# A Hyena filter computed ahead of the first dense product, with its spectra in the residual's tiles

## The edit

The filter's layers, taps and spectra move from the attention steps to the head, ahead of the first dense product. Their inputs (`pos_w1`, `pos_z`, `pos_w2`, `pos_w3`, `decay`, and `dft_in` into the third place of the weight ring) are loaded there, between x and the modulation weights; `dft_in` is loaded again before the attention steps, for the spectra of u. x is loaded into the tiles of the modulated x and normed in place; the filter's spectra are copied to the residual's tiles, and x is loaded a second time, into these, after the spectral products. The idle products of the head are gone. The slot loads of the second query slot and of the first key slot wait for the last tap and for the spectra. GpSimd makes the filter's sums ahead of those of u. The spectral products move from the steps 12 and 15 to the steps 9 to 13. The small vector constants of the recurrence (some twenty operations on 128x16) move from the head to the MLP. Cut to its core:

```diff
-        taps_sum = place("taps_sum", [P, 4, T], at=first_at + 4 * 4 * T)
+        k_minus = place("k_minus", [P, 4, T], at=first_at + 4 * 4 * T)
-        decay, dft_in, dft_back = ring_in
+        decay, filter_dft = ring_in[1], ring_in[2]
+        taps_sum, taps_diff = ring_f[:, 1], ring_f[:, 2]
+        dft_in, dft_back = ring_in[1], ring_in[2]
         u_cols, u_spec = ring_f[:, 0], (ring_f[:, 1], ring_f[:, 2])
-        taps_diff = xz[:, 4:8, :]
-
-        hidden1, hidden2 = big[:, 27, 0:256], big[:, 31, 0:256]
+
+        hidden1, hidden2 = big[:, 31, 0:256], big[:, 31, 256:512]
         filter_w = staging
-        k_spec = ([small[:, 6, :], small[:, 7, :], staging[:, 0, :], staging[:, 1, :]], [big[:, 27 + f, :] for f in range(4)])
+        tap_temps = extra[:, 2, :], extra[:, 3, :]
+
+
+        FILTER_USES = [(part, f, odd) for odd in range(2) for f in range(2) for part in range(2)]
+        FILTER_BANKS = (7, 7, 7, 7, 4, 5, 7, 4)
+
+        def k_even(part, f):
+            return h[:, 2 * f + part, :]
+
+        def k_odd(part, f):
+            return h[:, 4 + 2 * f + part, :]
+        k_pair = [[(k_even(part, f), k_minus[:, 2 * f + part, :])[i] for f in range(2) for i in range(2)] for part in range(2)]
...
-        BEHIND = {12: [("product", 0, 1)], 15: [("product", 1, 1), ("times", 0), ("times", 1)]}
+        BEHIND = {9: [("product", 0, 1)], 11: [("product", 1, 1)], 12: [("times", 0)], 13: [("times", 1)]}
...
             load(vec[:], a["vec"], "vec_loaded")
+            load(small[0:33, 6, 0:64], a["pos_w1"], "filter_loaded")
+            load(small[0:33, 7, :], a["pos_z"], "filter_loaded")
+            for r in range(2):
+                load(small[64 * r:64 * r + 64, 6, 64:128], a["pos_w2"], "filter_loaded")
             for half in range(2):
                 k4 = slice(4 * half, 4 * half + 4)
-                load(h[:, k4, :], a["xT"].rearrange("(k p) t -> p k t", p=P)[:, k4, :], "x_loaded%d" % half)
-            for n in range(CTX_ADA_N):
+                load(xz[:, k4, :], a["xT"].rearrange("(k p) t -> p k t", p=P)[:, k4, :], "x_loaded%d" % half)
+            for r in range(2):
+                load(filter_w[64 * r:64 * r + 64], a["pos_w3"].rearrange("p (a n) -> p a n", a=2), "filter_w_loaded")
+            load(decay, a["decay"].rearrange("(k p) t -> p k t", p=P), "decay_loaded")
+            load_first_ada(0)
+            load(filter_dft, a["dft_in"].rearrange("(k p) f -> p k f", p=P), "dft_loaded")
+            for n in range(1, CTX_ADA_N):
                 load_first_ada(n)
             load_slot(mixed[0], 0)
             load(big[:, 0:4, :].rearrange("p a (b t) -> p (a b) t", t=C),
                  a["ctxT"].rearrange("(k p) t -> p k t", p=P), "ctx_loaded")
+            eng.wait_ge(S("tap_read").sem, 8)
             load_slot(mixed[0], 1)
             load(big[:, 28:30, :], a["rope1"].rearrange("b p t -> p b t"), "rope1_loaded")
             load(cond_row[:], a["c_row"], "row_loaded")
             load(big[:, 30, :], a["v_bias"], "rope1_loaded")
+            eng.wait_ge(S("fill_out").sem, fill_at["filter", len(FILTER_USES) - 1])
             load_slot(mixed[1], 0)
             load(ident[:], a["ident"], "ident_loaded")
-            load(causal[:], a["causal"], "causal_loaded")
+            load(causal[:], a["causal"], "ident_loaded")
             load_stage(mixed[1], 1)
             load_stage(mixed[2])
             hy, out1 = mixed[3], mixed[4]
-            for s in range(3):
-                load_slot(hy, s)
-            eng.wait_ge(slot_done.sem, hy.slot0)
-            load(small[0:33, 6, 0:64], a["pos_w1"], "filter_loaded")
-            load(small[0:33, 7, :], a["pos_z"], "filter_loaded")
-            for r in range(2):
-                load(small[64 * r:64 * r + 64, 6, 64:128], a["pos_w2"], "filter_loaded")
-            load_stage(hy, 3)
-            eng.wait_ge(slot_done.sem, hy.slot0 + 4)
-            load(decay, a["decay"].rearrange("(k p) t -> p k t", p=P), "decay_loaded")
+            load_stage(hy)
             eng.wait_ge(slot_done.sem, hy.slot0 + 5)
             load(dft_in, a["dft_in"].rearrange("(k p) f -> p k f", p=P), "dft_loaded")
             eng.wait_ge(slot_done.sem, hy.slot0 + 6)
             load(dft_back, a["dft_back"].rearrange("k p t -> p k t"), "dft_back_loaded")
-            eng.wait_ge(staging_used.sem, out1.staged0)
-            for r in range(2):
-                load(filter_w[64 * r:64 * r + 64], a["pos_w3"].rearrange("p (a n) -> p a n", a=2), "filter_w_loaded")
-            eng.wait_ge(S("taps_used").sem, 4)
             load_slot(out1, 0)
-            eng.wait_ge(S("fill_out").sem, fill_at["k", 1, 1, 1])
+            eng.wait_ge(S("fill_out").sem, fill_at["u", 1, 1, 1])
             load_slot(out1, 1)
+            eng.wait_ge(S("product_ready").sem, 2)
+            for half in range(2):
+                k4 = slice(4 * half, 4 * half + 4)
+                load(h[:, k4, :], a["xT"].rearrange("(k p) t -> p k t", p=P)[:, k4, :], "x_loaded%d" % half)
             eng.wait_ge(S("conv_out").sem, 4)
...
+            def taps(t):
+
+                if t == 0:
+                    eng.wait_ge(L("filter_w_loaded").sem, L("filter_w_loaded").next(me, 2))
+                    eng.wait_ge(S("sines").sem, 2)
+                rows = slice(64 * (t // 2), 64 * (t // 2) + 64)
+                for half in range(2):
+                    if t:
+                        eng.wait_ge(S("tap_read").sem, 2 * t + half - 1)
+                    mm(B(4 + half), hidden2[rows, t % 2 * P:(t % 2 + 1) * P], filter_w[rows, half, :],
+                       start=True, stop=True).then_inc(S("tap_out").sem, 1)
+
+            def filter_spectrum(n):
+
+                part, f, odd = FILTER_USES[n]
+                if n == 0:
+                    eng.wait_ge(L("dft_loaded").sem, L("dft_loaded").next(me))
+                    eng.wait_ge(S("taps_used").sem, 2)
+                if n == 4:
+                    eng.wait_ge(S("taps_used").sem, 4)
+                if 1 <= n <= 3 or n == 7:
+                    eng.wait_ge(S("fill_read").sem, n if n <= 3 else 5)
+                if n == 6:
+                    eng.wait_ge(S("fill_read").sem, 4)
+                src = taps_diff if part else taps_sum
+                at = 256 * part + f * P
+                for t in (2 * odd, 2 * odd + 1):
+                    ins = mm(B(FILTER_BANKS[n]), filter_dft[:, t, at:at + P], src[:, t, :], start=t % 2 == 0, stop=t % 2 == 1)
+                me.count(ins.then_inc(S("fill_out").sem, 1), S("fill_out"))
+
             eng.wait_ge(S("consts_ready").sem, S("consts_ready").next(me))
-            me.count(mm(ps[:, 6, 0:2], ones[0:64, :], lamp[0:64, :], start=True, stop=True).then_inc(S("lam_sums").sem, 1), S("lam_sums"))
+            me.count(mm(ps[:, 6, 0:2], ones[0:64, :], lamp[0:64, :], start=True, stop=True).then_inc(S("small_out").sem, 1), S("small_out"))
+            filter_layer(0)
+            filter_layer(1)
             eng.wait_ge(S("silu_ready").sem, S("silu_ready").next(me))
+            taps(0)
+            first_sum_of(T)
+            taps(1)
             first_ada(0)
-            first_sum_of(T)
-            for n in range(1, CTX_ADA_N):
-                first_ada(n)
-                turn(n - 1)
-                idle_products((0, 10, 7, 0)[n], ps[:, 5, 0:P])
+            filter_spectrum(0)
+            taps(2)
+            filter_spectrum(1)
+            first_ada(1)
+            filter_spectrum(2)
+            turn(0)
+            filter_spectrum(3)
+            taps(3)
+            turn(1)
+            first_ada(2)
+            filter_spectrum(4)
+            filter_spectrum(5)
+            turn(2)
+            first_ada(3)
+            filter_spectrum(6)
             me.count(turn(CTX_ADA_N - 1).then_inc(S("ada_turned").sem, 1), S("ada_turned"))
-            idle_products(14, ps[:, 5, 0:P])
+            filter_spectrum(7)
             slot(mixed[0], 0, xh, xl, next_k)
...
+            layer_read(0)
+            act(warm[:], eps12[:], ACT.Sin)
+            x_in = [xz[:, k, :] for k in range(KD)]
+            loaded = {0: "x_loaded0", 4: "x_loaded1"}
+            first_squares(x_in, T, 0, loaded, range(0, 3))
+            sine(0)
+            layer_read(1)
+            first_squares(x_in, T, 0, loaded, range(3, 5))
+            sine(1)
+            first_squares(x_in, T, 0, loaded, range(5, KD))
             first_scale(T, 6, 1)
-            for n in range(CTX_ADA_N):
-                row_copy(n)
+            row_copy(0)
+            filter_read(0)
+            filter_read(1)
+            row_copy(1)
+            filter_read(2, 3)
+            row_copy(2)
+            filter_read(4, 5)
+            row_copy(3)
             split_hi(0)
+            filter_read(6)
             norm_his([xh[:, k, :] for k in range(KD)], [xz[:, k, :] for k in range(KD)])
+            filter_read(7)
             split_hi(1)
...
+            filter_angle(0)
+            summed(3, T)
+            filter_angle(1)
+            summed(KD, T, 3)
```

(159 more changed lines are left out.)

130 lines of the change are left out of this document (26 added, 104 removed).

## The computation

```python
# x (1, 512, 1024) f32, ctx (1, 256, 1024) f32, HY_WIDTH = 512
def _hyena_filter(seq_len, w1, b1, f1, w2, b2, f2, w3):
    ...                                     # z: (512, 33), cosines and sines of positions
    hdn = jnp.sin(f1 * (z @ w1 + b1))       # 33 -> 64
    hdn = jnp.sin(f2 * (hdn @ w2 + b2))     # 64 -> 64
    h = (hdn @ w3).astype(jnp.float32).reshape(seq_len, 2, HY_WIDTH)
    ...
    h = h * jnp.exp(-t * jnp.abs(deltas)[None, :])[:, None, :]
    return jnp.concatenate([h[:, 0], jnp.zeros((1, HY_WIDTH), jnp.float32), h[:0:-1, 1]], axis=0)

def _long_conv(u, k2, bias):
    l = u.shape[1]
    uf = u.astype(jnp.float32)
    U = jnp.fft.rfft(uf, n=2 * l, axis=1)
    K = jnp.fft.rfft(k2, axis=0)
    y = jnp.fft.irfft(U * K[None], n=2 * l, axis=1)[:, :l]
    return (y + uf * bias.astype(jnp.float32)).astype(u.dtype)

def _hyena(p, conv_w, conv_b, filt, bias):
    p = _short_conv3(p, conv_w, conv_b)
    x0, x1, v = jnp.split(p, 3, axis=-1)
    return x0 * _long_conv(v * x1, filt, bias)

# in the first block
p_lat = a_lat @ mix_w_in[e] + mix_b_in[e]
...
y_lat = jnp.concatenate([att_l, hy_l], axis=-1) @ mix_w_out[e] + mix_b_out[e]
h_lat = h_lat + mod_l[2] * y_lat
```

## Where the time went without the edit

| | |
|---|---|
| time, median of 3 runs | 2500.11 us (2500.08 to 2500.24) |
| profiled execution, span | 2495.9 us |
| TensorE busy | 2433.6 us, 98% of the span |
| VectorE busy | 1708.5 us, 68% |
| ScalarE busy | 991.9 us, 40% |
| GpSimd busy | 164.0 us, 7% |
| chain that ended last | TensorE 80%, VectorE 11%, ScalarE 3%, issue 3%, DMA 2% |
| first dense product starts | 39.64 us |
| product back to positions (line 1093) starts | 356.35 us |

### Profiler output for the unedited kernel

How to read it: one execution, slowest core, us unless ns; L and a number is a source line. 1 busy time by engine, 2 the same in 40 slices (tenths; PEclk the granted TensorE clock), 3 DMA queues, 4 the chain that set the end, 5 groups by cost and what they waited for, 6 DMA issues and landing times.

```text
span 2495.9 us, 28198 instructions
## 1 busy us (share of the span) xinstructions
PE 2433.6 (98%) x11057; PEld 1952.2 (78%) x11057; DVE 1708.5 (68%) x2247; ACT 991.9 (40%) x1332; POOL 164.0 (7%) x236
## 2 busy tenths in 40 slices
PE   7999899999999999999999999999999999999998
PEld 4876368888888888888778788888877787888887
DVE  7985687865658955668987785554699876733334
ACT  4244334522423522333855443122348554421221
POOL 0100240000000000000000000000001000000000
PEclk9999999999999999999999999999999999999999
DMA  8431003555552454553211235554532112223222
GB/s 331 174 115 59 17 30 119 191 182 202 177 208 82 161 182 164 173 174 125 91 62 56 79 107 163 175 185 150 178 120 78 53 47 85 101 78 117 87 89 86
DMA packets 67291, 315.42 MB, mean 126 GB/s; under 512 B 7223, under 2 KB 14775, under 8 KB 45144
## 3 DMA queue, kind: packets, MB, share of 16 engines
q1 hardware_dynamic: 41816, 221.34, 25.6%
q0 software_dynamic: 25344, 92.29, 11.5%
HBM read 311.50 MB, written 2.10 MB: 126 GB/s over the span
## 4 chain that ended last, share of the span: by engine, by line
PE 80%; DVE 11%; ACT 3%; issue 3%; DMA 2%; SPq 0%; POOL 0%; DVEq 0%; ACTq 0%
PE psum L780 22%; PE psum L782 22%; PE psum L781 22%; PE psum L1286 3%; PE psum L1011 2%; PE psum L1271 1%; DVE w_lo L2081 1%; DMA big<-in_ada_first 1%; PE psum L1067 1%; PE psum L1157 1%; PE psum L954 1%; DMA w_raw<-in_w 1%; PE psum L1342 1%; ACT w_hi L1468 1%; DVE cols L2404 1%
## 5 line engine op out<-in xcount | busy, mean ns | idle before, releaser
L2081 DVE TENSOR_TENSOR w_lo<-w_raw,w_hi 128x2048 fp32r<-128x2048 f32 (+1 forms) x192 | 419.0, 2183 | 320.7 <-ACT w_hi L1468 318.2
L780 PE MATMUL psum<-x_hi,w_hi 128*128 128x512 f32 x1568 | 617.0, 393 | 7.4 <-DVE w_lo L2081 5.3
L782 PE MATMUL psum<-x_hi,w_lo 128*128 128x512 f32 x1568 | 610.3, 389 | 0.0
L781 PE MATMUL psum<-x_lo,w_hi 128*128 128x512 f32 x1568 | 610.1, 389 | 0.0
L1468 ACT ACTIVATE w_hi<-w_raw 128x2048 fp32r<-128x2048 f32 (+1 forms) x192 | 350.5, 1825 | 490.2 <-DMA w_raw<-in_w 489.5
L781 PE MATMUL psum<-hidden_lo,w_hi 128*128 128x512 f32 (+1 forms) x971 | 375.4, 387 | 0.0
L780 PEld LDWEIGHTS psum<-x_hi,w_hi 128*128 128x128 f32 x1568 | 294.4, 188 | 73.4 <-DVE w_lo L2081 8.9
L780 PE MATMUL psum<-hidden_hi,w_hi 128*128 128x512 f32 (+1 forms) x907 | 351.2, 387 | 0.0
L782 PE MATMUL psum<-hidden_hi,w_lo 128*128 128x512 f32 (+1 forms) x907 | 350.5, 386 | 0.0
L781 PEld LDWEIGHTS psum<-x_lo,w_hi 128*128 128x128 f32 x1568 | 294.4, 188 | 63.6 <-issue 3.1
L782 PEld LDWEIGHTS psum<-x_hi,w_lo 128*128 128x128 f32 x1568 | 294.3, 188 | 61.3
(11 more groups left out here) (496 smaller groups left out, 3440.8 us busy)
## 6 DMA issues: line engine op xcount, KB each, us to landing
w_raw<-in_w SPq DMA_DIRECT2D x160, 1024.0 KB, 4.9
ada_w<-in_ada POOLq DMA_DIRECT2D x158, 512.0 KB, 3.9
w_raw<-in_w SPq DMA_DIRECT2D x32, 704.0 KB, 4.0
big<-in_ada POOLq DMA_DIRECT2D x18, 512.0 KB, 5.4
big<-in_ada_first SPq DMA_DIRECT2D x8, 1024.0 KB, 13.0
extra<-in_w_uq SPq DMA_DIRECT2D x8, 384.0 KB, 3.2
residual<-in_xT SPq DMA_DIRECT2D x2, 1024.0 KB, 6.8
cond_row<-in_c_row SPq DMA_DIRECT2D x4, 512.0 KB, 4.7
```

Source lines behind the costliest of these rows:

```text
L780: mm(o, w_h, x_h, start=first, stop=False)
L781: mm(o, w_h, x_l, start=False, stop=False)
L782: return mm(o, w_l, x_h, start=False, stop=last)
L2081: v.tensor_tensor(wl[:, r, 0:n], raw[:, r, 0:n], wh[:, r, 0:n].bitcast(f32), ALU.subtract).then_inc(w_split.sem, 1)
```

## Expected

The prediction took the head to end with the modulation weights' transfers and the attention steps to be bounded by TensorE. 2500 less 20 us (attention steps) plus 11 us (head) gave 2491 us, range 2481 to 2503.

## Measured

About level: a run takes 0.4% more time than it did.

The changed kernel took 2509.59 us (median of 5 runs, 2508.78 to 2513.14) against 2500.24 us (median of 5 runs of the kernel before); the ratio is 1.004, with an interval of 1.0027 to 1.0052. It is slower, by 9.35 us. The profiled execution has a span of 2507.2 us against 2495.9.

The account below looks back on a forecast made before the run.

Parts of the forecast that it names:

- The removed work (28 us of TensorE's path): Attention steps: taps 9.5 us, filter spectra 7.8 + 7.7 us and 3.2 us of pauses leave TensorE's path, 28 us.
- almost no pauses: Attention steps before the change: TensorE bounds them and has almost no pauses while the filter's work runs.
- I take 8 us off: 20 us gained: Attention steps: of the 28 us removed, 8 are lost to pauses in steps without fillers; 20 us are gained.
- The pauses carry a clock loss: Attention steps: the clock may dip in the pauses that open without fillers; no size of its own.
- The first dense product at about 51 us, 11 later: Head: moved products fit only partly into TensorE's idle time, so the first dense product starts 11 us later than 39.64.
- The 6 us of transfers: Head: about 2.6 MB loaded ahead of the last modulation weights cost 6 us at the DMA rate.
- The strongest way to the other side: Head costs 20 us (lower clock, late taps), attention steps return only 14: 2506 us; slower by over 0.2% had chance 0.15.
- The second load of x and the moved vector constants: Loading x again behind the spectral products and moving the small constants are both off the path; no cost.

## Afterwards

### Why the prediction was wrong

The prediction was 2491 us, faster, with 20 us gained in the attention steps and 11 us lost in the head. The measured time is 2509.59 us against 2500.24 before. Both terms missed, each by about 10 us, and the main cause of the outcome is the two together. The head lost 19.8 us, because TensorE, which works through its products in order, is now the path there, and nearly all of the moved filter work stands in its queue ahead of the last modulation turn. And the attention steps gave back only 10.1 us, because VectorE's spectral product behind step 9 keeps the next maxima waiting. With VectorE's products alone put back behind the steps 12 and 15 the kernel took 2498.14 us against 2500.55 for the kernel before beside it, a difference within the interval of the ratio (0.9984 to 1.0004), and the attention steps were 23.4 us shorter than before (108.7 against 132.1).

**The removed work (28 us of TensorE's path): right in its work, not in its pauses.** Taps 9.5 us, spectra 15.5 us and some 3 us of pauses were read from the rows of the kernel before. TensorE's busy time in the attention steps fell by 25.1 us in the kernel with late products (116.5 to 91.4). The pauses did not fall: they were 15.7 us before, which is more than the "almost no pauses" of the prediction, and 17.3 in that kernel.

**"I take 8 us off: 20 us gained": the failed step of the attention term.** The prediction reasoned that pauses would open in the steps without fillers and priced them at 8 us, and it counted the earlier place of VectorE's spectral products as a help at the end of the stage. For the missing fillers alone 8 us was too much: with late products some 5 us of the 28 were lost. In the changed kernel 18 were, and 13.3 of them come from the earlier place (122.0 against 108.7 us). Before, a product of six operations stood behind step 12, where TensorE had turns, a last spectrum, scores and idle products in its queue, and waited 0.41 us behind it. Moved to step 9 it runs from 301.31 to 310.2 us, ahead of the maxima, and TensorE waits 11.02 us. Its operations take 1.64 us there instead of 0.69, because GpSimd's products run at the same time; with those left out the wait was 6.67 us, and with VectorE's products late 2.21 us. The other moved product, behind step 11, ran with GpSimd idle beside 5.39 us of queued products of TensorE, and TensorE waited 0.76 us. So an early product does harm where TensorE has nothing queued to cover it, and more so beside GpSimd. The trace of before already had the slow operations, in the same product (GpSimd is busy beside the first line and idle as the second starts):

```profile
324.02 1.64 DVE L2486 TENSOR_TENSOR t<-ring_f,big 128x512 f32<-128x512 f32 x1
...
327.37 0.69 DVE L2489 TENSOR_TENSOR ring_f<-ring_f,big 128x512 f32<-128x512 f32 x1
```

It also had the reads of the maxima as what the exponentials wait for; the prediction used neither. This fits the Trainium skill, GPSIMD Engine Reference, section 1 (Specifications), by which the SBUF interfaces of GpSimd are shared with VectorE, with contention for instructions with two SBUF inputs: the trace agrees, 1.64 against 0.69 us.

**The pauses carry a clock loss: foreseen, not priced by itself.** In the stretch from 300 to 320 us the mean granted clock is 0.57, and the first product behind the pause takes 2.04 us instead of 1.02. The Trainium skill, TensorE: Matmul & The Clock Gate, section "What's actually happening", names the two states, 1.2 GHz when idle and 2.4 GHz when busy; the doubled durations agree.

**"The first dense product at about 51 us, 11 later": the failed step of the head term.** It started at 59.41 us. The prediction added up waits (6 us of transfers, taps behind VectorE's norm) and put most of the moved products into TensorE's idle time. There is not enough of it. Before, TensorE's stretch from the first modulation product to the end of the last turn went from 14.79 to 34.9 us, and all the room in it was 5.8 us: a wait of 1.54 us and these idle products:

```profile
22.62 2.48 PE L867 MATMUL psum<-ones 128*128 128x128 f32 x20
...
27.80 1.81 PE L867 MATMUL psum<-ones 128*128 128x128 f32 x14
```

In the changed kernel TensorE can't start a tap before the second sine, at 16.13 us, and from there to the last turn, at 54.7 us, it works without a pause: 11.3 us of taps, 13.2 us of spectra ahead of that turn, 8.8 us of modulation products, 3.4 us of turns and 2.0 us of row sum, 38.6 us by the pieces of the chain. So 24.5 us of moved work met 5.8 us of room. The stretch begins 1.3 us later and is 18.4 us longer (38.6 against 20.1), and these are the 19.8 us. The terms should have been added as work on one queue. Idle products put into that queue at 45.5 us confirmed it: 9.2 us of them moved the first dense product by 8.8 us.

**The 6 us of transfers: too small, and hidden.** With the transfers alone added to the kernel before, its first dense product moved by 8.5 us (39.64 to 48.11), and the time by 9.5 us. In the changed kernel TensorE is behind by more than that and waits for no modulation weights, so this is not added to the 19.8 us. It suggests that a faster queue alone would bring the first dense product no further than about 48 us; no run tested that.

**The start at the lower clock: a part of the head's loss whose size stays open.** The first two pairs of taps, the row sum and the first modulation product take 12.7 us of the chain; in a run with 52 idle products ahead of them the same four pieces took 1.98, 1.13, 1.98 and 1.90 us, 7.0 in all. So up to 5.7 us are at stake. Neither of two attempts moved the first dense product by more than 0.2 us: 52 idle products let the shorter pieces give back 5.2 us, but had held the queue for 5.3 us themselves (start at 59.50 us), and 20 of them kept the clock up for the first taps only, since the row sum then waited for VectorE (59.22 us).

**The strongest way to the other side came nearest.** It was put at 2506 us, with a head that costs 20 us, by taps at the lower clock and VectorE's late taps, and 14 us back in the attention steps, by their latency. The head's size was met (19.8 us), its cause only in part: the lower clock was there, with at most 5.7 us, but TensorE never waited for VectorE's taps, and the larger part is the queue's own work. The attention steps gave 10.1 us, and what took them under the predicted 20 was the place of VectorE's products. That the forecast of this case is so near the measured time is therefore partly luck.

**The second load of x and the moved vector constants: right, as far as the traces show.** x is loaded again from 348.7 us on; it has landed by 356.8 and is first read at 391.6. The part behind the output product, where both take effect, is longer by no more than profiles of unchanged code differ (2127.7 us against 2125.0 and 2128.2).

### What to carry to other kernels

Work moved into an engine's "idle" stretch is free only for the part that can start before that engine's other work must: add all that stands in the queue ahead of the releasing instruction, from the first moment that the moved chain can run, and compare this sum with the old release. When filler work is taken out of a latency-bound loop, look next at what stands in the other engines' queues ahead of the loop's own steps, and put long vector operations where TensorE has products queued to cover them, above all when GpSimd works at the same time.

### What the runs showed of the hardware that was not expected

- Less work was hardly less time. With seven of the filter's spectra in the head cut to an eighth of their columns the granted clock fell to 0.50 for the stretch from 40 to 60 us, the same modulation product took 3.59 us instead of 1.90, and the first dense product came only 0.85 us earlier.
- The mean granted clock of the first stretches is no guide to their speed here: the changed kernel shows 1.00 from 0 to 40 us, while its first two pairs of taps take 3.75 us each and the later ones 1.98; with 52 idle products ahead of them the stretches show 1.00 as well, and the first taps take 1.98.
- One idle fp32 product of 128x128 by 128x128 is two instructions and took about 0.23 us (40 in 9.2 us).
- VectorE's operations slow down beside GpSimd's by kind: with two tiles of 128x512 in SBUF as inputs from 0.69 to 1.64 us, with one of 128x768 from 0.62 to 1.71 us, and a reduction of 128x768 from PSUM not at all (1.95 us for two, beside GpSimd at 301.47 us with the products late, and with GpSimd idle at 310.26 us in the changed kernel).
